# Loads in order of need at the head and between super tiles, and one tile's output ahead of the other tile's last gates

## The edit

It reorders work and adds no arithmetic but one small activation at the head, which loads ScalarE's table early. Seven constant tensors become one (`CST`), four masks one (`MASKS`); at the head the constants go ahead of x, and both queues wait for tile 0's x before they issue tile 1's x, the biases, and all weights behind the first piece. Each chunk of x has a semaphore of its own. In layers with two tiles the first chunk of tile 0's convolution branch (four projections) stands ahead of tile 1's q, k and v, and layer constants and attention begin later in the list. At the end of a super tile with two output tiles, tile 0's gates 6 and 7 and its w_o come ahead of tile 1's gates 6 and 7; half of tile 0's output is kept in the space of `PA` and `PB` until it is stored; gates use six PSUM banks there and count as long steps, so that norms are woven between them. At the end of the first super tile, the norm of the next tile 0 is woven into the gates. The sample caches of the last super tile's first layer, and its biases, are loaded earlier. The diff is cut to its core.

```diff
                 x = Item(si=si, l=l, tl=tl, c=c)
-                if now.get("gates"):
-                    x["gates"] = now["gates"]
+                if tl.t in last_read:
+                    x["gates"] = last_read[tl.t]
...
             for c in range(NCH):
-                weave.after(1 + c // 2, squares[c], tag)
-                weave.after(2 + c // 2, sums[c], tag)
-            weave.after(6, factor, tag)
+                weave.after(3 + c // 2, squares[c], tag)
+                weave.after(4 + c // 2, sums[c], tag)
+            weave.after(8, factor, tag)
             for c in range(NCH):
-                weave.after(6 + c // 4, products[c], tag)
+                weave.after(8 + c // 4, products[c], tag)
+
+    def fetch_cache(si, l):
+        it = Item(si=si, l=l)
+        it["ck"] = cks.take()
+        it["cv"] = cvs.take()
+        do("cache", it)
+        return it["ck"], it["cv"]
...
-            it = Item(si=si, l=l, sample=sample, mixed=now.get("mixed"))
+            it = Item(si=si, l=l, sample=sample)
             if "att" in now:
                 it["att"] = now["att"]
             do("layer", it)
-            if sample:
-                it = Item(si=si, l=l)
-                it["ck"] = ck_slot = cks.take()
-                it["cv"] = cv_slot = cvs.take()
-                do("cache", it)
+            if sample and l > 0:
+                caches = fetch_cache(si, l)
+            if l == 1 and si + 1 < len(STS) and any(tl.sample for tl in tiles_of(si + 1)):
+                do("bias", Item(si=si + 1, sample=True))
+
+            at_end = l == L - 1
+            more = si + 1 < len(STS)
+
+            def load_next(tl, ec, last):
+
+                for tn in tiles_of(si + 1):
+                    if tl.c0 <= tn.c0 < tl.c0 + tl.n:
+                        do("load", Item(si=si + 1, tl=tn, c=ec, after=last))
+
+            def follow(sn, ln, tn, behind):
+
+                squares, sums, factor, products = norm_steps(sn, ln, tn)
+                tag = ("xn", tn.t)
+                for c in range(NCH):
+                    weave.after(behind(c), squares[c], tag)
+                    weave.after(behind(c) + 1, sums[c], tag)
+                weave.after(behind(NCH - 1) + 1, factor, tag)
+                for c in range(NCH):
+                    weave.after(behind(NCH - 1) + 2 + c * 5 // 8, products[c], tag)
...
+            begun = [0]
+
+            def dense_long(i):
+                while begun[0] < len(atts) and begun[0] * (len(dense) - 6) <= (i - 4) * len(atts):
+                    scores, outs = atts[begun[0]]
+                    scores()
+                    for k, out in enumerate(outs):
                         weave.after(3 + k, out)
-                    begun += 1
-                weave.long(fn)
+                    begun[0] += 1
+                weave.long(dense[i])
+
+            for tl in tiles_kv:
+                weave.need(("xn", tl.t))
...
+                if (si, l) == (0, 0) and tl is tiles_kv[0]:
+                    weave.after(12, lambda: do("spatial", Item()))
+                if len(tiles) == 2 and tl.t == tiles[0].t:
+                    for i in range(4):
+                        dense_long(i)
+
+            do("constants", Item(si=si, l=l, sample=sample, mixed=now.get("mixed")))
+            if at_end and more:
+                for tl in full:
+                    if tl.t not in [tk.t for tk in tiles]:
+                        for c in range(NCH):
+                            load_next(tl, c, ("xn", (si, l, tl.t, NCH - 1)))
+            for i in range(4 if len(tiles) == 2 else 0, len(dense)):
+                dense_long(i)
...
+            late = at_end and more
+            accs = {}
+
+            def gate(j, tl, i):
+                def step():
+                    key = (si, l, tl.t, j, i)
+                    it = Item(si=si, l=l, tl=tl, j=j, i=i, w=W["g%d" % j], t_end=tiles[-1].t)
+                    ring = psum_late if late else psum
+                    it["psa"] = ring.take()
+                    it["psg"] = ring.take()
+                    it["psa"].until = ("tg", key)
+                    it["psg"].until = ("tgh", key)
+                    it["tg"] = tmps.take()
+                    it["tg"].until = ("m", key)
+                    if i == 0:
+                        accs[tl.t] = it["tg"]
+                    it["acc"] = acc = accs[tl.t]
+                    do("gate", it)
+                    if i == 2:
+                        acc.until = ("m", (si, l, tl.t, j, 2))
+                        if tl is tiles[-1]:
+                            piece_done(W["g%d" % j], it["psg"])
+                        last_read[tl.t] = it["psg"]
+                return step
+
+            def gates(j, tl):
+                for i in range(3):
+                    if late:
+                        weave.long(gate(j, tl, i))
                     else:
-                        assert [tk.n for tk in tiles if tk.t == tl.t] == [tl.n]
-            for tl in tiles:
+                        gate(j, tl, i)()
+
+            def output(tl):
                 if not at_end:
                     for tn in tiles_at(si, l + 1)[0]:
                         if tn.t == tl.t:
                             follow(si, l + 1, tn, lambda c: c + 1)
-                elif si + 1 < len(STS):
-                    follow(si + 1, 0, tiles_of(si + 1)[tl.t], lambda c: c + 9)
+                elif more:
+                    follow(si + 1, 0, tiles_of(si + 1)[tl.t], lambda c: c + (9 if tl is not tiles[-1] else 10))
                 for ec in range(8):
-                    it = Item(si=si, l=l, tl=tl, ec=ec, e4=ec % 4, w=W["o%d" % (ec // 4)])
+                    it = Item(si=si, l=l, tl=tl, ec=ec, e4=ec % 4, w=W["o%d" % (ec // 4)], kept=late and tl is not tiles[-1] and ec >= 4)
 
                     def proj():
                         it["ps"] = psum_dense.take()
                         it["ps"].until = ("res", (si, l, tl.t, ec))
-                        if at_end:
+                        if at_end and not it["kept"]:
                             it["y"] = tmps.take()
                             it["y"].until = ("y_out%d" % it["y"].index, (si, tl.t, ec))
                         do("o", it)
                     weave.long(proj)
-                    if at_end and si + 1 < len(STS):
+                    if late:
                         load_next(tl, ec, ("res", (si, l, tl.t, ec)))
                     if tl is tiles[-1] and ec % 4 == 3:
                         piece_done(W["o%d" % (ec // 4)], it["ps"])
-            if at_end and si + 1 < len(STS):
-                do("bias", Item(si=si + 1, sample=any(tl.sample for tl in tiles_of(si + 1))))
+
+            if late:
+                if any(tl.sample for tl in tiles_of(si + 1)):
+                    caches = fetch_cache(si + 1, 0)
+                for tl in full:
+                    if tl.t not in [tk.t for tk in tiles]:
+                        last_read[tl.t] = zc_last
+                        follow(si + 1, 0, tiles_of(si + 1)[tl.t], lambda c: c + 2)
+                    else:
+                        assert [tk.n for tk in tiles if tk.t == tl.t] == [tl.n]
+            if late and len(tiles) == 2:
+                for j in range(6):
+                    for tl in tiles:
+                        gates(j, tl)
+                for tl in tiles:
+                    gates(6, tl)
+                    gates(7, tl)
+                    output(tl)
+            else:
+                for j in range(8):
+                    for tl in tiles:
+                        gates(j, tl)
+                for tl in tiles:
+                    output(tl)
...
+        YK = [T[:].rearrange("p c n -> p (c n)").bitcast(F32).rearrange("p (c n) -> p c n", c=4) for T in (PA, PB)]
...
+        MASKS = sb("MASKS", [128, 4, 128], BF16)
+        BD64, IDENTB, TRI, BDM = [MASKS[:, i, :] for i in range(4)]
...
+        def y_kept(tl, ec):
+
+            return YK[(ec - 4) // 2][:, 2 * (ec % 2):2 * (ec % 2) + 2, tl.c0 // 2:(tl.c0 + tl.n) // 2]
...
+            act.activation(SSS[0][:, 3:4], EPSC[:, 0:1], AF.Ln).then_inc(up("a_se", "begun"), 1)
...
                     if l == 0:
-                        q.wait_ge(*at("x_in%d" % tl.t, (si, tl.t, NCH - 1)))
+                        q.wait_ge(*at("x_in%d_%d" % (tl.t, c), si))
                     else:
                         q.wait_ge(*at("res", (si, l - 1, tl.t, c)))
-                    if (si, l) > (0, 0):
+                    if "gates" in it.held:
                         q.wait_ge(*at("ps", it["gates"]))
...
+                    if it["kept"]:
+                        dve.scalar_tensor_tensor(y_kept(tl, ec), PSB[it["ps"].index][:, 0:tl.n].rearrange("p (a b) -> p a b", a=2), 0.25,
+                                                 xT[:, ec, tl.cols].rearrange("p (a b) -> p a b", a=2),
+                                                 op0=ALU.mult, op1=ALU.add).then_inc(up("res", (si, l, tl.t, ec)), 1)
+                        continue
...
```

(99 more changed lines are left out.)

## The computation

```python
q, k, v, z_a, gate_b, gate_c, h_b, z_b, u, v_c, z_c, g = split(rmsnorm(x) @ w_in)   # 1024 -> 7936 columns
y_a = sliding_window_attention(rmsnorm(q), rmsnorm(k), v)       # window 128, 8 heads on 2 kv heads, sinks
y_b = gate_b * causal_conv3(gate_c * h_b)
y_c = u * (tril(w_s) @ rmsnorm(v_c) + b_s)                      # chunks of 128 positions, 4 groups
gates = sigmoid(g + b_gate)                                     # 3 branches x 1024
m = sum_i gates[i] * ((silu(z_i) * y_i) @ w_out_i)              # i = a, b, c
x = x + m @ w_o
```

## The kernel as it stood

| | before |
|---|---|
| median time, us (3 runs, 3258.13 to 3264.99) | 3260.27 |
| time of the profiled execution, us | 3262.84 |
| span of its slowest core (core 0), us | 3261.3 |
| spans of the 8 cores, us | 3246.3 to 3261.3 |
| mean granted TensorE clock, by core | 0.965 to 0.971 |
| busy: PE, PE weight load | 89%, 49% |
| busy: DVE, ACT, POOL | 49%, 34%, 38% |
| a load of one x chunk of tile 0, KB and us to landing | 256.0, 12.1 |
| a load of a weight piece, KB and us to landing | 1024.0, 8.8 |

### Profiler output for the unedited kernel

The page is one execution under the profiler, slowest core; times in us unless marked ns, Lnnn a source line. Parts: engine busy times, 40 slices in busy tenths (PEclk is TensorE's granted clock), DMA queues, the critical chain, the costliest instruction groups (busy, mean ns, idle before and its releaser), DMA issues.

```text
span 3261.3 us, 55657 instructions; the slowest of 8 cores (3246.3 to 3261.3 us)
## 1 busy us (share of the span) xinstructions
PE 2918.0 (89%) x18119; PEld 1591.1 (49%) x18308; DVE 1595.6 (49%) x2799; ACT 1103.7 (34%) x2090; POOL 1248.9 (38%) x1296
## 2 busy tenths in 40 slices
PE   3899898998689989998999997689989998999899
PEld 1455565554345544554554453344545554554454
DVE  2734736444283266247326622473376248426733
ACT  3323424342333253243225321422342243225321
POOL 0632533434164335426433532253244325432532
PEclk8899999999799999999999998799999999999999
DMA  7454565788736344533633446425354443545342
GB/s 160 78 109 85 94 121 105 136 151 149 153 67 120 74 75 89 102 68 69 120 75 74 85 84 135 93 54 100 62 94 87 85 75 66 102 75 94 57 91 72
DMA packets 71606, 308.47 MB, mean 95 GB/s; under 512 B 17184, under 2 KB 28448, under 8 KB 42016
## 3 DMA queue, kind: packets, MB, share of 16 engines
q0 software_dynamic: 43968, 262.29, 44.9%
q1 hardware_dynamic: 27360, 42.61, 4.5%
HBM read 555.86 MB, written 19.15 MB: 176 GB/s over the span
## 4 chain that ended last, share of the span: by engine, by line
PE 76%; DVE 10%; issue 6%; ACT 2%; POOL 2%; DMA 2%; SPq 2%; DVEq 0%; POOLq 0%; ACTq 0%
PE ps L798 45%; PE ps L970 12%; PE ps L983 6%; PE ps L938 4%; PE ps L902 4%; DVE tmp L1227 3%; DVE xnT L1131 2%; POOL bt L1361 2%; DVE tmp L1119 1%; PE ps L861 1%; PE ps L892 1%; DVE tmp L1230 1%; DMA CW<-cw 1%; PE ps L809 1%; DVE tmp L1233 1%
## 5 line engine op out<-in xcount | busy, mean ns | idle before, releaser
L798 PE MATMUL ps<-xnT,ring 128*128 128x384 bf16 (+5 forms) x9833 | 1903.4, 341 | 127.9 <-DVE xnT L1131 71.5
L798 PEld LDWEIGHTS ps<-xnT,ring 128*128 128x128 bf16 x9888 | 934.8, 99 | 910.2 <-issue 221.6
L1294 DVE SCALAR_TENSOR_TENSOR tmp<-tmp,ps 128x384 f32<-128x384 f32 (+3 forms) x552 | 321.2, 583 | 839.1 <-ACT tmp L1101 566.0
L1101 ACT ACTIVATE tmp<-ps,BGH 128x384 f32<-128x384 f32 (+3 forms) x552 | 333.6, 604 | 826.7 <-PE ps L798 813.8
L1320 POOL DMA_DIRECT2D ring<-wp x240 | 136.5, 569 | 736.0 <-PE ps L826 374.7
L1361 POOL TENSOR_TENSOR bt<-PA,BIAS 128x512 bf16<-128x512 f32 x296 | 389.3, 1344 | 46.4 <-ACT PA L1056 45.5
L1419 POOL TENSOR_TENSOR tmp<-tmp 128x384 f32<-128x384 f32 (+3 forms) x184 | 193.3, 1051 | 518.0 <-DVE tmp L1294 517.8
L983 PE MATMUL ps<-MBR,ring 128*128 128x384 bf16 (+3 forms) x1456 | 277.2, 340 | 3.3 <-POOL MBR L1419 2.7
L1419 POOL TENSOR_TENSOR MBR<-tmp 128x384 bf16<-128x384 f32 (+3 forms) x184 | 194.3, 1056 | 202.1 <-DVE tmp L1294 198.7
L997 ACT ACTIVATE tmp<-ps 128x512 f32<-128x512 f32 (+3 forms) x200 | 99.3, 497 | 464.4 <-PE ps L798 456.2
L1056 ACT ACTIVATE PA<-ps 128x512 f32<-128x512 f32 x296 | 167.2, 596 | 231.4 <-POOL bt L1361 128.2
(11 more groups left out here) (107 smaller groups left out, 2571.4 us busy)
## 6 DMA issues: line engine op xcount, KB each, us to landing
ring<-wp POOLq DMA_DIRECT2D x132, 1024.0 KB, 8.8
ring<-wp POOLq DMA_DIRECT2D x96, 1152.0 KB, 10.0
xT<-xp SPq DMA_DIRECT2D x24, 256.0 KB, 12.1
ring<-wp POOLq DMA_DIRECT2D x12, 512.0 KB, 5.0
yp<-tmp SPq DMA_DIRECT2D x16, 256.0 KB, 6.4
sko<-ck SPq DMA_DIRECT2D x4, 960.0 KB, 15.9
svo<-cv SPq DMA_DIRECT2D x4, 960.0 KB, 21.5
xT<-xp SPq DMA_DIRECT2D x16, 192.0 KB, 15.4
```

The source lines that it names most:

```text
L798: mm = pe.matmul(out, w[:, k, c0:c0 + nc_], xnT[:, k, cols], start=(k == 0), stop=(k == NCH - 1))
L1101: act.activation(TMPS[tg.index][:, 0:tl.n], PSB[psg.index][:, 0:tl.n], AF.Tanh, bias=BGH[:, bcol:bcol + 1], scale=0.5).then_inc(up("tgh", ...
L1294: dve.scalar_tensor_tensor(tg[:, 0:n], tg[:, 0:n], 1.0, PSB[it["psa"].index][:, 0:n], op0=ALU.add, op1=ALU.mult).then_inc(up("tg", key), 1)
```

## Measured

New time over old: 0.9915, so faster.

The changed kernel took 3233.03 and 3232.84 us, against 3259.56 us (median of 4) before: a ratio of 0.9915, 95% interval 0.9891 to 0.9939, so 27 us faster. Forecast were 3200 us and at most 3228.

A forecast was written before the change was run, and what follows sets the result against it. The prediction took the kernel, where the change acts, to be bound by arrivals, not by TensorE's work. Its terms, 15 + 34 + 11 = 60 us, gave 3200 us, range 3170 to 3228, with 0.92 for faster.

The forecast's parts named there:

- the head: Before the first projection: constants loaded ahead of x start it near 30 instead of 50.06 us; 15 us kept as gain.
- the turns: At both turns of a super tile: of 46 us TensorE idle time, 34 us expected back.
- the convolution: Layers with two tiles: tile 0's first chunk ahead of tile 1's projections starts VectorE sooner, about 1 us in 11 layers.
- the first step: At the head: constants ahead of x land near 20 us, so the first projection starts near 30, 20 us earlier.
- The reason given: At the turns: one tile's norm, output and reload run under the other's gates, squares wait by chunk; 34 us back.
- the rival: Early convolution holds up tile 1's projections on VectorE's queue, 60 us over 11 layers, about 3280 us; slower had 0.04.

## Afterwards

### Why the prediction missed: a cost in nine layers that it did not count

**The main cause.** The change was forecast to save 60 us and saved 27. The missing 33 us were lost in the outputs of the nine layers that do not end a super tile. There the change also moved the next layer's norm closer: its sums, matmuls in TensorE's queue, stood one long step (a group of eight output matmuls) behind ScalarE's squares instead of two. ScalarE can't make tile 1's squares that fast, because tile 0's factor (table load, Ln and Exp, 2.6 us from 1439.95 to 1442.58) falls between them; TensorE waited 1.98 us for a square where it had waited 0.52, and ran its next groups of eight matmuls in 2.06 and 2.43 us instead of 1.46. The stretch from the first gate to the last output grew by 2.7 to 4.3 us in each of the nine layers, 34 us together. With the lag of two put back in these layers alone, all nine stretches had the length of before and the kernel took 3198.22, 3200.50 and 3217.20 us, median 3200.50, where 3200 had been forecast for the whole change.

**What the clock did.** The groups of 2.06 and 2.43 us lie behind the 1.98 us wait, and the granted clock of two stretches of 5 us there was 0.81 and 0.85; inside them, from 1445 to 1447 us, it was 0.50:

```profile
1441.00:1446.00 5.00, 3.02 (x14) 1.49 (x13) 2.43 (x4) 2.31 (x5) 0.00 (x0) 0.81 0.00 0
1445.00:1447.00 2.00, 2.00 (x8) 0.93 (x7) 1.46 (x3) 0.52 (x1) 0.00 (x0) 0.50 0.00 0
1446.00:1451.00 5.00, 5.00 (x27) 2.54 (x26) 4.08 (x8) 1.57 (x3) 0.53 (x1) 0.85 0.00 0
```

and at the same place before it was 1.00:

```profile
1441.00:1446.00 5.00, 4.48 (x29) 2.73 (x29) 4.79 (x9) 1.91 (x5) 0.53 (x1) 1.00 0.38 66
```

(columns: stretch, its length, busy us and count of PE, PE weight load, DVE, ACT, POOL, then granted clock, DMA share, GB/s). The Trainium skill ("TensorE: Matmul & The Clock Gate", section "What's actually happening") gives the clock two levels, 2.4 GHz and half of that; the 0.50 agrees, and 0.81 and 0.85 are means of stretches that held both. So of this layer's loss of about 4.2 us some 1.8 us are longer waits for squares (2.3 against 0.5), 1.6 us the two slow groups, and the rest was not traced.

The clock is the smaller part. On this core it fell in four of the nine stretches, at 1.6 us each an estimated 6 of the 34 us; in the other five it was 1.00, and they grew by 2.7 to 4.3 us as well. With the factor alone moved one step later, TensorE waited about as long in sum (1.28, 0.62 and 0.16 us), the groups stayed at 1.46 us, the clock at 1.00, the nine stretches were still 27 us longer than before, and the kernel took 3228.98 and 3246.47 us. So the factor's place among the squares is not the cost; the shorter lag is. Whether the sums' lag alone or that of the products too must go back to two was not tried.

**The step that failed.** The forecast was a sum of three terms: 15 us for the head, 34 for the turns, 11 for the convolution. It had no term for the shorter lag in the nine layers that do not end a super tile: it put that at nothing, without a reason, and it measured 34 us. At that place TensorE had almost no idle time before (0.52 us), so a shorter lag could win next to nothing. That it would lose could be read from the trace before: the factor took 2.6 us on ScalarE there too (1438.39 to 1441.02), longer than one group of eight matmuls (1.46 us) and shorter than two.

**The head: the first step was right, its worth was not.** The small constants, loaded ahead of x, were to bring the first projection from 50.06 to about 30 us, and 15 of those 20 us were to stay. The first projection came at 28.18 us, but the layer up to z_a got only 6.8 us shorter. Tile 1's x, now held back, landed at 49.7 us; ScalarE squares in order, and tile 0's own activations stood behind those squares: it waited 3.24, 5.87 and 1.14 us for three chunks between 37 and 50 us.

```profile
40.22 0.52 ACT L1052 ACTIVATE xnT<-xT 128x384 bf16<-128x384 f32 x1 [3.24 <-DMA xT<-xp]
...
48.14 0.52 ACT L1052 ACTIVATE xnT<-xT 128x384 bf16<-128x384 f32 x1 [5.87 <-DMA xT<-xp]
49.80 0.52 ACT L1052 ACTIVATE xnT<-xT 128x384 bf16<-128x384 f32 x1 [1.14 <-DMA xT<-xp]
```

The DMA share was 0.98 and 1.00 from 20 to 60 us, so with the transfers this busy, holding loads back mostly moved the wait from tile 0 to tile 1. The weights issued by GpSimd and the x issued by SyncE share this time; the Trainium skill ("DMA: Bandwidth & Descriptors", section "Issuing engines are not separate DMA queues") says that DMAs run on the same 16 engines whichever engine issued them; a share of 0.98 and 1.00 with both in flight agrees.

**The turns: about right in size, not for the reason given.** 34 us were forecast, out of 46 us of idle time in two windows of 40 us. The layers behind the two turns got 14.4 and 33.6 us shorter, 48 in all; with the convolution's old order (and the lag of two) they got 38.5 us shorter, so some 9 of the 48 belong to the convolution. The window at the second turn had cut off most of its longest wait, 25.53 us up to 2049.56: TensorE's five waits from 2005 to 2074 come to 42.6 us before (8.70, 25.53, 2.60, 3.81, 1.95) and four of them to 16.3 us after (2.68, 3.96, 0.85, 8.85). The reason given, one tile's output and reload under the other's last gates, gained nothing on balance at the second turn: with all gates first and then both outputs the layer behind it was 12.9 us longer, the gates and outputs ahead of it 9.5 us shorter, and the kernel took 3232.78 and 3233.44 us in two runs of three (3254.82 in the third), the same as the changed kernel's 3232.84 and 3233.03. What the waits by chunk, the outputs kept in `PA` and `PB` and the earlier caches each gave stays open.

**The convolution ahead of tile 1's projections: right, for a reason not given.** 11 us were forecast, and the opposite, a hold-up of up to 60 us on VectorE's queue, was the rival. With the lag of two in both, the old order (attention's earlier start included) took 3216.85 and 3220.57 us against 3198.22 and 3200.50, so the move is worth some 18 us. It lost 6.8 us in the first super tile's later layers and won most in the third's, where TensorE's waits for GpSimd's attention products (8.8 and 2.8 us in one layer) fell to 0.6. That the three terms together, 60 us, were near what the kernel with the lag of two gained is luck: by the stretches the head gave some 8 us less than forecast, the turns without the convolution's part some 4 more and the convolution some 7 more.

### What to carry to other kernels

When steps are woven by lags, price each lag at the place where it is used: a step on the in-order engine that bounds the kernel should stand far enough behind its producer for the longest thing that can come between, here a 2.6 us factor against output groups of 1.46 us, for which two groups were enough and one was not. Where that engine is already without idle time, a shorter lag has nothing to win. And take a stall's length from the wait itself, from its start to its end, not from the idle part of a window laid around it.

### What the runs showed of the hardware

One operation of the convolution, VectorE's TENSOR_SCALAR over at most 128x512, took between 0.29 and 7.8 us in one execution (operation, count, duration in ns min/median/max, first and last start, forms), before and after:

```profile
L1227 DVE TENSOR_SCALAR tmp<-CE,CW x92: 288/1454/5468, 91.3 to 3060.5; 128x384 f32<-128x384 f32 x36, 128x512 f32<-128x512 f32 x32, 128x256 f32<-128x256 f32 x20, 128x128 f32<-128x128 f32 x4
```

```profile
L1272 DVE TENSOR_SCALAR tmp<-CE,CST x92: 289/519/7826, 56.9 to 3033.2; 128x384 f32<-128x384 f32 x36, 128x512 f32<-128x512 f32 x32, 128x256 f32<-128x256 f32 x20, 128x128 f32<-128x128 f32 x4
```

The median fell from 1454 to 519 ns though the forms are the same. Of the 108 executions of this line (these 92 and 16 for the samples), 3 ran clear of any of GpSimd's TENSOR_TENSOR before and 21 after; after, those 21 have a median of 485 ns and the 87 others one of 1283 ns, and the longest, 7826 ns, lay beside 7563 ns of GpSimd's work. The form does not explain it: of the 32 over 128x512, the 12 clear ones took 485 to 489 ns and the other 20 have a median of 4.8 us. The Trainium skill ("SBUF — State Buffer", section "SBUF: two separate sides") says that GpSimd and those VectorE instructions that run in a two-port mode, or that read two inputs from SBUF while GpSimd reads SBUF too, lock a shared pair of ports against each other for a whole instruction. The medians agree, but the trace does not show which mode this instruction ran in, and no run here took GpSimd's work away by itself. It is a likely reason for part of the 18 us of the convolution's move, which starts that chain before the attention products, but that was not isolated.
